# First expert pass of a PEER layer: low products one tile behind the high ones, three PSUM banks, five shared buffers, whole-tile steps

### What does this kernel compute?

```python
def block(xb):
    q = (xb @ wq).reshape(PEER_BLOCK, PEER_HEADS, 2, PEER_HALF)
    s = jnp.einsum('thsc,hskc->thsk', q, keys).astype(jnp.float32)
    top_s, top_i = lax.top_k(s, PEER_TOPK)
    ...
    gate = jax.nn.softmax(best_s, axis=-1).reshape(PEER_BLOCK, PEER_HEADS * PEER_TOPK)
    hid = jnp.einsum('td,tkd->tk', xb, jnp.take(u, e, axis=0)).astype(jnp.float32)
    wgt = (gate * jax.nn.gelu(hid)).astype(xb.dtype)
    return jnp.einsum('tk,tkd->td', wgt, jnp.take(v, e, axis=0))
```

### What does the change do?

TensorE runs all 16 high products of tile m, then the 8 low products of tile m - 1. Accumulators rotate over banks 0, 1 and 3 instead of 0 and 1; the routing scores, which used banks 2 and 3 in halves, use bank 2 in quarters. Loads, high copies and low subtractions work on whole tiles. The low half is written over the raw tile in place; the old raw and low buffers form five homes, and a home is loaded again when the low products of its tile have ended. The high copy into one of its two buffers waits for the high products and the low subtraction of the tile two before. The gelu of tile m - 1 follows the high copy of tile m + 2 and the gate copies of tile m.

```diff
-NU = 3
+NU = 5
...
+        u_homes = [uraw_at, uraw_at + D, cn_at + CN["eye"], ul_at, ul_at + D]
+        uraw = [take(D, at).rearrange("p (k n) -> p k n", k=KD) for at in u_homes]
+        ulow = [take(D, at, F32R).rearrange("p (k n) -> p k n", k=KD) for at in u_homes]
+        HB = (0, 1, 3)
...
-                    for half in range(2):
-                        ks = slice(4 * half, 4 * half + 4)
-                        if m >= NU:
-                            sp_.wait_ge(ul_ready, 2 * (i - NU) + half + 1)
-                        sp_.dma_start(uraw[m % NU][:, ks, :], ut[L, m][:, ks, :]).then_inc(u_in[m % NU][half], 16)
+                    if m >= NU:
+                        sp_.wait_ge(low_done, i - NU + 1)
+                    elif m >= 3:
+                        sp_.wait_ge(tile_done, L * TILES + PLE_0 + m - 2)
+                    sp_.dma_start(uraw[m % NU], ut[L, m]).then_inc(u_in[m % NU], 16)
...
-                def hidden(m, gates_of=None):
+                def hidden_high(m, gates_of=None):
                     i = L * NK + m
-                    j = m % 2
-                    if i > 1:
-                        pe.wait_ge(ge_out, i - 1)
+                    if m >= len(HB):
+                        pe.wait_ge(ge_out, i - len(HB) + 1)
+                    pe.wait_ge(uh_ready, i + 1)
                     for half in range(2):
-                        ks = range(4 * half, 4 * half + 4)
-                        pe.wait_ge(uh_ready, 2 * i + half + 1)
-                        for k in ks:
+                        for k in range(4 * half, 4 * half + 4):
                             for x_ in (xh, xl):
-                                mm(ps[:, j, 0:DT], uh[j][:, k, :], x_[:, k, :], start=(k == 0 and x_ is xh), stop=False)
-                        pe.wait_ge(ul_ready, 2 * i + half + 1)
-                        for k in ks:
-                            last = mm(ps[:, j, 0:DT], ul[j][:, k, :], xh[:, k, :], start=False, stop=(k == KD - 1))
-                        last.then_inc(half_done, 1)
+                                last = mm(ps[:, HB[m % len(HB)], 0:DT], uh[m % 2][:, k, :], x_[:, k, :],
+                                          start=(k == 0 and x_ is xh), stop=False)
+                        if half == 1:
+                            last.then_inc(high_done, 1)
                         if gates_of is not None:
                             gates(*gates_of, half)
...
+                def hidden_low(m):
+                    pe.wait_ge(ul_ready, L * NK + m + 1)
+                    for k in range(KD):
+                        last = mm(ps[:, HB[m % len(HB)], 0:DT], ulow[m % NU][:, k, :], xh[:, k, :], start=False, stop=(k == KD - 1))
+                    last.then_inc(low_done, 1)
...
-                def high_u(m, half):
+                def high_u(m):
                     i = L * NK + m
-                    act.wait_ge(u_in[m % NU][half], 16 * u_loads(L, m))
+                    act.wait_ge(u_in[m % NU], 16 * u_loads(L, m))
                     if m > 1:
-                        act.wait_ge(half_done, 2 * (i - 2) + half + 1)
-                    ks = slice(4 * half, 4 * half + 4)
-                    av(uh[m % 2][:, ks, :], uraw[m % NU][:, ks, :], ACT.Copy).then_inc(uh_ready, 1)
+                        act.wait_ge(high_done, i - 1)
+                        act.wait_ge(ul_ready, i - 1)
+                    av(uh[m % 2], uraw[m % NU], ACT.Copy).then_inc(uh_ready, 1)
...
                     for m in (2 * pair, 2 * pair + 1):
-                        if m + 2 < NK:
-                            high_u(m + 2, 0)
                         if b is not None and hot >= 0:
                             gates(b, 4 * hot + 2 * (m % 2))
-                        gelu(m)
                         if m + 2 < NK:
-                            high_u(m + 2, 1)
-                        save(m)
+                            high_u(m + 2)
                         if b is not None and hot >= 0:
                             gates(b, 4 * hot + 2 * (m % 2) + 1)
+                        if m > 0:
+                            gelu(m - 1)
+                            save(m - 1)
...
                 def low_u(m):
-                    for half in range(2):
-                        ks = slice(4 * half, 4 * half + 4)
-                        dve.wait_ge(uh_ready, 2 * (L * NK + m) + half + 1)
-                        tt(ul[m % 2][:, ks, :], uraw[m % NU][:, ks, :], uh[m % 2][:, ks, :].bitcast(F32), ALU.subtract).then_inc(ul_ready, 1)
+                    dve.wait_ge(uh_ready, L * NK + m + 1)
+                    tt(ulow[m % NU], uraw[m % NU], uh[m % 2].bitcast(F32), ALU.subtract).then_inc(ul_ready, 1)
```

More of the change, by code:

```diff
@@ L313, in trunk @@
         uraw_at = aligned(top[0])
-        uraw = [take(KD * P).rearrange("p (k n) -> p k n", k=KD) for _ in range(2)]
+        top[0] += 2 * KD * P
         assert CN["level"] + LEVELS * C == CN["reset"] and MW + LEVELS * C + C >= D
-        uraw.append(take(D, cn_at + CN["eye"]).rearrange("p (k n) -> p k n", k=KD))
         uh_at = aligned(top[0])
@@ L455, in trunk @@
         gate_saved = [sem(f"gate_saved{i}") for i in range(4)]
-        u_in = [[sem(f"u_in{i}{half}") for half in range(2)] for i in range(NU)]
+        u_in = [sem(f"u_in{i}") for i in range(NU)]
         v_in = [sem(f"v_in{i}") for i in range(NV)]
@@ L459, in trunk @@
         uh_ready, ul_ready = sem("uh_ready"), sem("ul_ready")
-        half_done = sem("half_done")
+        high_done, low_done = sem("high_done"), sem("low_done")
         ge_out = sem("ge_out")
@@ L560, in load_u @@
                     i = L * NK + m
-                    for half in range(2):
-                        ks = slice(4 * half, 4 * half + 4)
-                        if m >= NU:
-                            sp_.wait_ge(ul_ready, 2 * (i - NU) + half + 1)
-                        sp_.dma_start(uraw[m % NU][:, ks, :], ut[L, m][:, ks, :]).then_inc(u_in[m % NU][half], 16)
+                    if m >= NU:
[3 more added lines that the diff above has]
+                    sp_.dma_start(uraw[m % NU], ut[L, m]).then_inc(u_in[m % NU], 16)
                 def load_qb(b):
                     if b > 1:
-                        sp_.wait_ge(sc_done, L * 5 + 1 + 2 * (b - 1))
+                        sp_.wait_ge(sc_done, L * 9 + 1 + 4 * (b - 1))
                     sp_.wait_ge(q_saved, L * 16 + 16)
@@ L586, in load_v @@
                     if n < 2:
-                        sp_.wait_ge(ul_ready, (L + 1) * 2 * NK - 2 + 2 * n)
+                        sp_.wait_ge(low_done, (L + 1) * NK - 2 + n)
                     elif n < NV:
                         sp_.wait_ge(routed, (L + 1) * (2 + NB))
-                        sp_.wait_ge(sc_done, (L + 1) * 5)
+                        sp_.wait_ge(sc_done, (L + 1) * 9)
                     else:
@@ L596, in load_w @@
                     if n == 1:
-                        sp_.wait_ge(half_done, (L + 1) * 2 * NK)
+                        sp_.wait_ge(low_done, (L + 1) * NK)
                     if n >= NV:
@@ L1076, in scores @@
+                def scores(b, quarter):
+                    pe.wait_ge(sc_read, L * 8 + 4 * b + quarter)
+                    for q in range(4 * quarter, 4 * quarter + 4):
+                        last = mm(ps[:, 2, q % 4 * P:(q % 4 + 1) * P], qb[:, q, :], kT[:, q, :], start=True, stop=True)
                     last.then_inc(sc_done, 1)
@@ L1112, in _ @@
                         pe.wait_ge(qb_in, (L * (NB - 1) + b + 1) * 16)
-                        scores(2 * b, 0, qb)
                     for m in (2 * pair, 2 * pair + 1):
-                        hidden(m, (b, 4 * hot + 2 * (m % 2)) if b is not None and hot >= 0 else None)
+                        hidden_high(m, (b, 4 * hot + 2 * (m % 2)) if b is not None and hot >= 0 else None)
+                        if m > 0:
+                            hidden_low(m - 1)
                         if m == 3:
@@ L1119, in _ @@
                             scores_d()
-                        elif b is not None and b < NB - 1 and hot == 1 and m % 2 == 0:
-                            scores(2 * b + 1, 1, qb)
+                        elif b is not None and b < NB - 1 and hot in (1, 2):
+                            scores(b, 2 * (hot - 1) + m % 2)
+                hidden_low(NK - 1)
                 pe.wait_ge(gmat_out, (L + 1) * NB * GB)
@@ L1426, in _ @@
                 act.dma_start(query_d[:, :, :], qT[:, :, BLK:DT]).then_inc(q_saved, 16)
-                def high_u(m, half):
+                def high_u(m):
                     i = L * NK + m
-                    act.wait_ge(u_in[m % NU][half], 16 * u_loads(L, m))
+                    act.wait_ge(u_in[m % NU], 16 * u_loads(L, m))
                     if m > 1:
-                        act.wait_ge(half_done, 2 * (i - 2) + half + 1)
-                    ks = slice(4 * half, 4 * half + 4)
-                    av(uh[m % 2][:, ks, :], uraw[m % NU][:, ks, :], ACT.Copy).then_inc(uh_ready, 1)
+                        act.wait_ge(high_done, i - 1)
```

(39 more changed lines are left out.)

### What does the profiler show before the change?

The page is one execution under the profiler, slowest core; times in us unless marked ns, Lnnn a source line. Parts: engine busy times, 40 slices in busy tenths (PEclk is TensorE's granted clock), DMA queues, the critical chain, the costliest instruction groups (busy, mean ns, idle before and its releaser), DMA issues.

```text
span 3835.6 us, 66977 instructions
## 1 busy us (share of the span) xinstructions
PE 3596.4 (94%) x25154; PEld 3260.0 (85%) x25154; DVE 2946.9 (77%) x6574; ACT 1707.8 (45%) x3141; POOL 1018.5 (27%) x776
## 2 busy tenths in 40 slices
PE   8889999898989999999998899999989899999998
PEld 8868898898988888888897788988989898888887
DVE  5765358888979799999467655598889897999883
ACT  4332314674938533333334223137558394333332
POOL 3200341222323233333232003312223242333331
PEclk9988899999999999999999979999999999999999
DMA  3200227798897899999221002377988988999971
GB/s 119 67 2 3 70 83 236 239 310 305 285 340 255 304 370 366 366 365 348 78 72 56 2 2 79 112 243 247 322 288 296 322 285 325 361 365 365 365 275 64
DMA packets 511935, 858.83 MB, mean 224 GB/s; under 512 B 37600, under 2 KB 328960, under 8 KB 510592
## 3 DMA queue, kind: packets, MB, share of 16 engines
q1 hardware_dynamic: 312160, 430.30, 32.2%
q0 software_dynamic: 92416, 336.17, 25.3%
q10 hardware_dynamic: 107040, 88.10, 6.9%
HBM read 763.53 MB, written 90.89 MB: 223 GB/s over the span
## 4 chain that ended last, share of the span: by engine, by line
PE 76%; DVE 12%; DMA 6%; ACT 2%; issue 1%; DVEq 1%; POOL 1%; ACTq 0%
PE ps L1134 28%; PE ps L725 10%; PE ps L1063 10%; DMA expert_inputs<-m 6%; PE ps L731 5%; PE ps L1066 5%; PE ps L1100 5%; DVE m L2124 2%; PE ps L862 2%; PE ps L746 1%; PE ps L701 1%; DVE m L2135 1%; PE ps L872 1%; PE ps L875 1%; DVE m L2017 1%
## 5 line engine op out<-in xcount | busy, mean ns | idle before, releaser
L1134 PE MATMUL ps<-m,m 128*128 128x512 f32 x4608 | 1065.0, 393 | 7.8 <-DVE m L2191 7.8
L1134 PEld LDWEIGHTS ps<-m,m 128*128 128x128 f32 x4608 | 867.2, 188 | 205.4 <-issue 8.4
L1063 PE MATMUL ps<-m,m 128*128 128x384 f32 x4096 | 833.1, 345 | 25.4 <-ACT m L1441 24.7
L1063 PEld LDWEIGHTS ps<-m,m 128*128 128x128 f32 x4096 | 724.8, 192 | 32.5 <-ACT m L1441 31.0
L685 POOL DMA_INDIRECT m<-in_u,m x320 | 353.1, 1103 | 1018.7 <-DVE m L2135 871.1
L685 POOL DMA_INDIRECT m<-in_v,m x320 | 363.1, 1135 | 749.1 <-DVE ps L2203 550.8
L1529 ACT ACTIVATE m<-m 128x1024 fp32r<-128x1024 f32 x256 | 271.2, 1060 | 641.0 <-PE ps L1134 640.1
L1066 PE MATMUL ps<-m,m 128*128 128x384 f32 x2048 | 456.1, 344 | 60.2 <-DVE m L2124 59.9
L725 PE MATMUL ps<-m,m 128*128 128x272 f32 x3648 | 468.5, 289 | 6.1 <-ACT m L1207 4.6
L725 PEld LDWEIGHTS ps<-m,m 128*128 128x128 f32 x3648 | 460.6, 188 | 9.3 <-issue 5.0
L1434 ACT ACTIVATE m<-m 128x512 fp32r<-128x512 f32 x512 | 318.2, 624 | 278.4 <-PE ps L1066 212.3
(11 more groups left out here) (288 smaller groups left out, 4111.1 us busy)
## 6 DMA issues: line engine op xcount, KB each, us to landing
m<-in_ut SPq DMA_DIRECT2D x512, 256.0 KB, 5.2
m<-in_v SPq DMA_DIRECT2D x256, 512.0 KB, 6.0
expert_inputs<-m ACTq DMA_DIRECT2D x256, 192.0 KB, 4.2
m<-expert_inputs SPq DMA_DIRECT2D x256, 192.0 KB, 6.2
gate_matrix<-m ACTq DMA_DIRECT2D x32, 1024.0 KB, 12.9
m<-gate_matrix SPq DMA_DIRECT2D x256, 128.0 KB, 5.0
m<-in_w_in SPq DMA_DIRECT2D x44, 512.0 KB, 3.9
m<-in_wq SPq DMA_DIRECT2D x32, 512.0 KB, 3.9
```

The lines of the kernel that those rows point to most:

```text
L1063: mm(ps[:, j, 0:DT], uh[j][:, k, :], x_[:, k, :], start=(k == 0 and x_ is xh), stop=False)
L1134: last = mm(ps[:, 2 * t + a, :], lhs[s][:, t * BLK:(t + 1) * BLK], rhs[s][:, a * 512:(a + 1) * 512], start=(n + w == 0), stop=(n == NK - 1 ...
```

### How long did it take before?

| what | value |
| --- | --- |
| time, median of 3 (lowest to highest) | 3833.34 us (3833.26 to 3844.98) |
| span of the profiled execution | 3835.6 us |
| TensorE matmul busy | 3596.4 us (94%) |
| VectorE busy | 2946.9 us (77%) |
| ScalarE busy | 1707.8 us (45%) |
| GpSimd busy | 1018.5 us (27%) |

### What was expected?

TensorE was taken to set the end, waiting in the first expert pass, with VectorE setting the pace once bursts are hidden. Gains of 36, 13 and some 15 us gave about 65 us off: 3768 us, range 3722 to 3818 us.

### What happened to the run time?

New time over old: 1.0059, so slower.

The changed kernel takes 3854.38 us (median of 5, 3848.22 to 3865.62) against 3834.56 us (median of 5, 3833.26 to 3844.98) for the kernel before: a ratio of 1.0059, 95% interval 1.0041 to 1.0077. It is 19.8 us slower.

A forecast was written before the change was run, and what follows sets the result against it.

The forecast's parts named there:

- the gate stretch was taken as full and so as safe: Gate window of the first expert pass: called full next to the routing window, with no gain or loss forecast for it.
- My way to the other side: First pass: later 512 KB loads hold in-order ScalarE, also waiting on VectorE; 0.1 us lost per 256 tiles, 3860 us; slower 0.10.
- The wait for the low half: TensorE's idle ahead of the low products, 60.2 us: some 6 us back per routing stretch, 36 us for six.
- that it sets the pace once bursts are hidden: Routing window: VectorE, busy 45.19 of 50 us, sets the pace after buffering hides bursts of a few microseconds.
- half of the bank waits: High products' 25.4 us idle, nearly all for gelu freeing a PSUM bank: a third bank takes half back, 13 us.
- My third gain: First expert pass: some 15 us off from clock and shorter VectorE work.
- the three gains: First expert pass: 36 us low-half waits, 13 us bank waits, some 15 us clock and VectorE work; about 65 us off.

### Why was the prediction wrong?

I forecast 3768 us and 65 us off, and gave 3722 to 3818 us; the measured time is 3854 us. The direction was wrong too.

- **Main cause.** In the gate stretches, where TensorE builds the gate matrices between the products of a tile, ScalarE's new order puts the store of a gelu result directly behind the gelu. ScalarE waits there until its own gelu has ended and then issues the store, with 0.40 us of idle in each tile; before, the second half of the high copy covered both. ScalarE was busy 96.97 of 99.10 us in such a stretch already, so the tile's period grew from 6.31 to 6.73 us, and the six gate stretches from 591.4 to 626.5 us: 35.1 us lost. ScalarE's waits behind its gelu add up to 35.8 us in these six. With only the store moved behind the next high copy the kernel took 3813.3 us (0.9943 of the kernel before), with the gate stretches back at 586.0 us; with only that order put into the kernel before it took 3883.0 us; with the gate products spaced evenly instead, the time stayed at 3853.2 us.
- **The step that failed: the gate stretch was taken as full and so as safe.** I read there that TensorE was busy 50.00 of 50 us, and gave the stretch no term. The same row had ScalarE busy 48.97 of 50: two engines were near their limit, and the change reorders the second. My way to the other side, 3860 us, did name ScalarE's order, but with waits on the load and on VectorE, and 0.1 us in each of 256 tiles. That it lies near the measured time is luck: in the six gate stretches ScalarE shows no wait for a load or for VectorE. What it waits for is its own result, 0.40 us, in the 96 gate tiles of both layers.
- **The wait for the low half did go.** I gave 36 us for it; its idle time fell by 60.2 - 16.0 = 44.2 us. But part of it came back at the end of the routing, where TensorE now arrives sooner at the turn (it transposes the selection) and waits for the routing itself. First the waits view of the kernel before, then of the kernel after, both of the first layer (L1089 and L1094 are the turn, L2107 and L2111 the routing's last step; total us, times, longest):

```profile
PE ps L1089 <- DVE m L2107: 4.7, 2, 2.4
```

```profile
PE ps L1094 <- DVE m L2111: 18.1, 3, 7.8
PE ps L1064 <- ACT m L1448: 16.1, 10, 5.4
...
PE ps L1074 <- DVE m L2126: 7.9, 7, 1.8
```

  With the second layer's 17.5 us for 3.2, this wait grew by 27.7 us. VectorE was busy 119.87 of 129.50 us in the first routing stretch: that it sets the pace once bursts are hidden was foreseen, but not charged with enough.
- **The third bank did not help.** I took half of the bank waits back, 13 us, because a third bank would free the high products (L1064) from an earlier gelu (L1448); these waits grew by 9.2 us. By the program's order the bank bought no slack. An accumulator is now finished a tile later, by its low products, and between its last product and the first one that needs its bank again stand 24 products of other tiles, as before. The gelu that frees the bank also stands in ScalarE's order behind the high copy, and ScalarE's idle time ahead of the high copies grew from 278.4 to 407.1 us over both layers. Its waits in the first layer, before (L1441 is the gelu there) and after (L1441 is the high copy, L1448 the gelu):

```profile
ACT m L1441 <- DMA expert_inputs<-m: 54.2, 14, 7.1
```

```profile
ACT m L1441 <- DVE m L2126: 75.1, 26, 5.6
...
ACT m L1448 <- DMA expert_inputs<-m: 35.2, 12, 5.0
```

  The gelu waits for older stores to land as well, since there are still two gelu buffers, but that wait was longer before, so it is not what grew. All this is read from the program and the trace; neither a fourth bank nor a third gelu buffer was tried.
- **The rest.** My third gain, 15 us of clock and shorter VectorE work, was there: in the six routing stretches VectorE was busy 21.5 us less, and the granted clock was higher in five of the six (0.94 to 0.97 before, 0.95 to 1.00 after). But the three gains (36, 13 and 15 us) did not add up: the routing stretches gave 26.7 us in all, and 20.5 us of it came from the first stretch of each layer. In the other four the DMA engines were busy 0.94 to 0.97 of the time, which I had not looked at; whether that held the gain down was not tried. With the store moved, the whole change is worth 3833.91 - 3813.3 = 20.6 us: the mechanism that was forecast is there, at a third of the size. The 12.1 us at the edges of the stretches (the last low products now follow the last high ones, and the first gate products of a layer start later) were in no term of mine.

### What carries over to other kernels?

A window in which one engine is full has to be read for the others too: here ScalarE, busy for 98% of the stretch, had no room for 0.40 us more in a tile. Where an engine issues a transfer of its own result, put an operation that needs neither between the two, so that the wait and the issue run under it; when steps are merged, look at what the removed step was covering. Before a buffer is added, count the work between its last use and its next one, before and after. And before trusting a chain of waits, check by the program's counts that the releaser it names is the one that the waiting instruction needs.

### What was not expected of the hardware?

- In these gate tiles a store issued by ScalarE directly behind the gelu that it stores costs 0.40 us of ScalarE's time (0.33 us of it the issue), and nothing that can be seen when an operation of 0.62 us stands between. The Trainium skill, PSUM — Partial Sum Buffer, in its section "Engine vs sequencer instructions", says that ScalarE's queue is strictly first in, first out; the trace agrees, since the gate copy behind the store's issue began only at 1010.52, when the issue that began at 1010.15 had run its 0.33 us.
- The chain of waits put a gate stretch down to VectorE and TensorE, with the end of a VectorE operand and the start of the gate products both at 1009.85 us. It was a coincidence: those gate products needed ScalarE's operand, which ended at 1009.74, and with ScalarE's 0.40 us gone and VectorE's program the same, the period fell to 6.20 us (gate copies at 999.04 and 1005.24).
- GpSimd's gathers of rows of `u` show 1346 ns each where they showed 1103; it is busy 28% of the span, and what makes them longer was not tried.
